# Conditioning products of an inference step: from fp32 with the weight matrix stationary to fp32r parts with the weight matrix moving

## The edit

Each of the 32 units becomes one half of the contraction (4 of 8 blocks) for 256 columns of the conditioning matrix. The small operand is stationary now: 4 columns, the hi parts and the lo parts of the two conditions. The matrix moves, 256 columns a product, once as a hi part and once as a lo part, so a unit is again 8 products. Their result is 4 rows of 256; ScalarE copies it to SBUF after every second unit, TensorE transposes it in two pieces, ScalarE copies these, and VectorE adds the hi and lo results at the end. ScalarE makes the hi part of each unit (`ada_split`), VectorE the lo part (`ada_lo_part`, 128 x 1,024 elements) at fixed places of its program. The products no longer stand spread over a step but in its token groups: behind each k of the last group of both u tiles, and in tiles 3 and 7 (i = 0: 2, 4, 6, 8) of `q_half`.

TensorE:

```diff
-            def ada_part(x, k):
-
-                if k == 0:
-                    if x % 8 == 0 and x >= 16:
-                        pe.wait_ge(q.adaU_ok, x // 8 - 1)
-                    pe.wait_ge(ada_in[x % 2], 16 * (2 + x // 2 + 1))
-                b, col = ada_at(x)
-                last = mm(ps[:, b, col:col + 2], ada_w[:, x % 2, k, :], cs[:, k, :], k == 0, k == KT - 1)
-                if k == KT - 1:
+            def ada_rows_turn(ch):
+
+                pe.wait_ge(q.adaU_ok, 2 * ch + 1)
+                for m in range(2):
+                    last = pe.transpose(ps[:, 6 + ch % 2, 256 + 4 * m:260 + 4 * m], row_s[0:4, m * P:(m + 1) * P], ident[0:4, 0:4])
+                last.then_inc(q.ada_used, 1)
+            def ada_part(x, step):
+
+                k, part = divmod(step, 2)
+                if step == 0:
+                    if x % 2 == 0 and x >= 2:
+                        ada_rows_turn(x // 2 - 1)
+                    if x % 2 == 0 and x >= 4:
+                        pe.wait_ge(q.adaU_ok, x - 2)
+                    pe.wait_ge(q.ada_lo, x + 1)
+                w = ada_h[:, k, :] if part == 0 else ada_l[:, x % 2, k, :]
+                last = mm(ps[0:4, ada_bank(x), 0:256], cs4[:, x % 2 * 4 + k, :], w, x % 2 == step == 0, x % 2 == 1 and step == 7)
+                if step == 7:
                     last.then_inc(q.ada_used, 1)
...
-                               between=lambda k: ada_among(ada_unit_of(i, e), KT * g + k, 1, 3))
+                               between=lambda k: ada_part(4 * i + e, k) if g == NTG - 1 else None)
...
-                        if i == 0 and t < 4:
-                            ada_among(t // 2, t % 2 * KT + k, 1, 2)
-                        elif t < 8:
-                            ada_among(ada_unit_of(i, 2 + t // 4), t % 4 * KT + k, 1, 4)
+                        if ada_q_piece(i, t) is not None:
+                            ada_part(ada_q_piece(i, t), k)
```

ScalarE (`ada_after(x)` follows `u_out(i, e)` and the tiles of `q_out` that have a unit):

```diff
+            def ada_split(x):
+
+                if x:
+                    act.wait_ge(q.ada_used, ada_done(x - 1))
+                act.wait_ge(ada_in[x % 2], 16 * (2 + x // 2 + 1))
+                copy(ada_h[:, :, :], ada_w[:, x % 2, :, :]).then_inc(q.ada_hi, 1)
...
+            def ada_after(x):
+
+                if x + 1 < 32:
+                    ada_split(x + 1)
+                if x % 2 == 0 and x >= 2:
+                    ada_mods(x // 2 - 1)
+                if x % 2:
+                    ada_rows(x // 2)
+                if x + 2 < 32:
+                    ada_load(x + 2)
```

VectorE:

```diff
+            def ada_lo_part(x):
+
+                dve.wait_ge(q.ada_hi, x + 1)
+                dve.tensor_tensor(ada_l[:, x % 2, :, :], ada_w[:, x % 2, :, :], Fv(ada_h[:, :, :]), ALU.subtract).then_inc(q.ada_lo, 1)
+            ADA_AFTER = {i: {0: 0, 3: 1, 5: 2, 7: 3, 8: 4} if i == 0 else {0: 4 * i + 2, 4: 4 * i + 3, 8: 4 * i + 4} for i in range(0, KT, 2)}
             for i in range(KT):
                 h, g = divmod(i, 2)
+                if i:
+                    ada_lo_part(4 * i + 1)
                 if g:
-                    taps_u(i, range(CW))
+                    taps_u(i, range(1))
+                    ada_lo_part(4 * i + 2)
+                    taps_u(i, range(1, 12))
+                    ada_lo_part(4 * i + 3)
+                    taps_u(i, range(12, 27))
+                    if i + 1 < KT:
+                        ada_lo_part(4 * i + 4)
+                    taps_u(i, range(27, CW))
                 else:
                     for t in range(NT):
                         rotate(h, t)
+                        if t in ADA_AFTER[i]:
+                            ada_lo_part(ADA_AFTER[i][t])
                         taps_u(i, range(2 * t, 2 * t + 2))
                     taps_u(i, range(2 * NT, CW))
```

## The computation

```python
def adaln(cond, w, b):
    return jax.nn.silu(cond.astype(jnp.float32)) @ w.astype(jnp.float32) + b.astype(jnp.float32)

mod_ctx = adaln(c_ctx[None], ada_w, ada_b)        # ada_w: (1024, 6144)
mod_lat = adaln(c,           ada_w, ada_b)

sh1, sc1, g1, sh2, sc2, g2 = jnp.split(mod, 6, axis=-1)
h = rms_norm(x, n1_pre) * (1 + sc1) + sh1
proj = h @ w_in            # q, k, v, g_ret, u_a, u_b, gate_ret, gate_conv; w_in: (1024, 8192)
u = depthwise_conv(u_a * jax.nn.sigmoid(u_b), cdw_w, cdw_b)    # width 31
# ... retention, projections, then g1, sh2, sc2, g2 are used
```

## The kernel as it stood

| what | value |
| --- | --- |
| time, median of 3 runs | 2193.71 us (2192.1 to 2196.99) |
| time of the profiled execution | 2195.91 us |
| its span in the profile | 2193.8 us |
| PE busy | 2137.7 us, 97% of the span |
| DVE busy | 1608.9 us, 73% |
| ACT busy | 784.2 us, 36% |
| POOL busy | 966.8 us, 44% |
| chain that ended last, share of PE | 89% |
| granted TensorE clock, mean | 0.992 of full speed |
| PE busy, 260 to 340 us | 80.00 of 80.00 us |
| DVE busy, 260 to 340 us | 66.42 of 80.00 us |
| fp32 conditioning products, matmul records in the stage | 512, first at 97.1, last at 724.3 us |

### Its profile

One profiled execution on the slowest core, in us unless ns is written; L12 is line 12 of the kernel. 1 busy time (PEld: TensorE's weight loads), 2 busy tenths in 40 slices (PEclk: granted clock), 3 DMA queues, 4 the chain that ended last, 5 costly groups with the idle time before them and its releaser, 6 DMA issues.

```text
span 2193.8 us, 31486 instructions
## 1 busy us (share of the span) xinstructions
PE 2137.7 (97%) x12411; PEld 1960.5 (89%) x12411; DVE 1608.9 (73%) x1826; ACT 784.2 (36%) x1326; POOL 966.8 (44%) x619
## 2 busy tenths in 40 slices
PE   6899999999999899999999999999999999999998
PEld 3888988988988899999899998889999999978886
DVE  3689589589589477787446536699898989766775
ACT  3401201201201256665548233244343333334342
POOL 1313423423423356665382220046656656565653
PEclk9999999999999999999999999999999999999999
DMA  9333333442332445555464344212232323375653
GB/s 297 115 121 102 118 124 99 126 123 93 126 109 93 145 153 172 163 157 156 162 212 147 125 168 144 96 41 80 70 82 61 91 61 91 108 296 183 200 181 127
DMA packets 246578, 291.77 MB, mean 133 GB/s; under 512 B 12225, under 2 KB 198945, under 8 KB 246433
## 3 DMA queue, kind: packets, MB, share of 16 engines
q1 hardware_dynamic: 178385, 221.33, 31.8%
q10 hardware_dynamic: 66640, 63.72, 9.0%
q0 software_dynamic: 1408, 4.72, 0.5%
HBM read 222.71 MB, written 67.01 MB: 132 GB/s over the span
## 4 chain that ended last, share of the span: by engine, by line
PE 89%; DVE 4%; DMA 3%; ACT 2%; POOL 1%; issue 1%; SPq 1%; ACTq 0%; DVEq 0%; POOLq 0%
PE ps L953 87%; DVE f_cv L2566 1%; DMA r_raw<-rT_d 1%; DVE T_raw L2526 1%; PE ps L1163 1%; DMA ada_p<-in_ada_w 1%; DVE A_lo L2198 1%; POOL O_lo L2099 0%; PE ps L1211 0%; DMA kv<-qkvg_d 0%; DMA g_raw<-g_d 0%; DMA sh_row<-gain_d 0%; DVE A_hi L2197 0%; POOL f_cv L2104 0%; PE ps L1296 0%
## 5 line engine op out<-in xcount | busy, mean ns | idle before, releaser
L2241 DVE SCALAR_TENSOR_TENSOR conv_y<-u_in,VC,conv_y 128x1167 f32<-128x1167 f32 x240 | 395.9, 1649 | 7.4
L1960 POOL TENSOR_TENSOR Wa_lo<-W_raw,Wa_hi 128x1024 fp32r<-128x1024 f32 x58 | 143.1, 2475 | 394.7 <-ACT Wa_hi L1419 394.5
L953 PE MATMUL ps<-A_hi,Wa_hi 128*128 128x384 f32 x768 | 272.4, 355 | 8.1 <-DVE A_lo L2198 7.3
L953 PE MATMUL ps<-A_hi,Wa_lo 128*128 128x384 f32 x768 | 260.2, 339 | 0.0
L953 PE MATMUL ps<-A_lo,Wa_hi 128*128 128x384 f32 x768 | 260.0, 339 | 0.0
L2566 DVE SCALAR_TENSOR_TENSOR f_cv<-f_in,VF,f_cv 128x1023 f32<-128x1023 f32 (+1 forms) x176 | 216.3, 1279 | 4.3 <-ACT f_cv L1847 2.6
L1960 POOL TENSOR_TENSOR D_lo<-F_raw,D_hi 128x1024 fp32r<-128x1024 f32 x66 | 162.3, 2462 | 100.6 <-ACT D_hi L1419 100.6
L2603 DVE TENSOR_TENSOR g_lo<-g_raw,g_hi 128x384 fp32r<-128x384 f32 x66 | 139.1, 2116 | 81.1 <-ACT g_hi L1419 80.9
L2099 POOL TENSOR_TENSOR O_lo<-E,O_hi 128x512 fp32r<-128x512 f32 x80 | 130.0, 1625 | 151.9 <-ACT O_hi L1419 151.9
L953 PE MATMUL ps<-Wb_hi,A_hi 128*128 128x512 f32 x432 | 179.7, 416 | 0.0
L2099 POOL TENSOR_TENSOR O_lo<-F_raw,O_hi 128x512 fp32r<-128x512 f32 x68 | 113.0, 1664 | 146.4 <-ACT O_hi L1419 146.4
(11 more groups left out here) (286 smaller groups left out, 5569.1 us busy)
## 6 DMA issues: line engine op xcount, KB each, us to landing
F_raw<-in_ffn_w_down SPq DMA_DIRECT2D x66, 512.0 KB, 3.7
F_raw<-in_ffn_w_up SPq DMA_DIRECT2D x44, 512.0 KB, 6.3
qt<-qkvg_d SPq DMA_DIRECT2D x36, 512.0 KB, 3.7
W_raw<-in_w_in SPq DMA_DIRECT2D x32, 512.0 KB, 5.3
W_raw<-in_w_in SPq DMA_DIRECT2D x64, 256.0 KB, 3.1
ada_w<-in_ada_w ACTq DMA_DIRECT2D x30, 512.0 KB, 4.3
g_d<-f_cv SPq DMA_DIRECT2D x22, 576.0 KB, 3.6
g_raw<-g_d SPq DMA_DIRECT2D x66, 192.0 KB, 3.7
```

Of the source, the lines that this page charges most:

```text
L953: return pe.matmul(out, l, r, start=start, stop=stop)
L1960: return pool.tensor_tensor(dst, x, Fv(hi), ALU.subtract)
L2241: dve.scalar_tensor_tensor(out=y, in0=x, scalar=tap, in1=y, op0=ALU.mult, op1=ALU.add).then_inc(q.conv_step, 1)
```

## A guess before measuring

TensorE sets the pace: odd u tiles 42 us more, transposes 5 us, 22 us saved elsewhere, so about 25 us more, plus perhaps 1 to 2 us of clock per stand; forecast 2224 us, 2207 to 2241 for 8 in 10.

## Timing with the edit

The kernel now needs 1.9% more time.

The changed kernel takes 2234.39 us (median of 4 runs, 2232.9 to 2239.68), the kernel before, measured with it, 2195.35 us (4 runs, 2192.1 to 2199.73). The ratio is 1.0192, 95% interval [1.0174, 1.021]: 39 us slower.

A forecast was written before the change was run, and what follows sets the result against it.

The forecast's parts named there:

- The step that bore it: Odd steps: unit 4i+1's lo part waits behind VectorE's last 13 taps; TensorE wants it at about 336 us, gets it about 348.
- The sum of TensorE's work: TensorE's conditioning: old products 58 us, new ones 31 us, 32 small transposes some 5 us; alone 22 us less.
- the four stands of 12 us: TensorE idle some 12 us for VectorE's lo part in each of the four odd steps; odd u tiles 42 us more.
- The idea that TensorE's new work is no cheaper: Rival from the experiments, no chance given: new products, transposes and subtractions cost the loss; without lo parts 2195 us or more.
- the other lo parts come just in time: VectorE's lo parts other than the late one in each odd step: ready when TensorE wants them, so no stands.
- The clock term: TensorE after each odd-step stand: a lower clock may add 1 to 2 us each.

## Looking back

### Why the prediction was right

**The main cause.** The change made the kernel 39 us slower (2234.4 against 2195.4 us) because the lo part of one unit of the conditioning matrix in each of the four odd steps stood behind the last 13 taps of VectorE's previous step. TensorE stood 10.5 to 10.9 us for it each time, and ran at half clock for some 5 us behind it. With only these four subtractions moved nine taps forward, and VectorE's work unchanged, the kernel took 2188.5 us, 0.2% less than the kernel before measured beside it (2192.4 us). Eight of each 10.5 us come from GpSimd: with its four weight subtractions at the start of each odd step cut to 16 of 1,024 columns, the taps behind the last rotation took 22.1 instead of 30.1 us, the stands fell to about 2.5 us, and the kernel took 2198.8 us.

**The step that bore it held.** The prediction laid TensorE's need and VectorE's order on one time axis: the lo part was wanted 21.8 us after the end of the last q tile and would be there 33.8 us after it. In the trace of the changed kernel it was wanted 22.8 us after it (328.5 to 351.3) and was there after 33.2 us. The stand was 10.5 us, where 12 were forecast: TensorE came 1.0 us later, and VectorE was 0.6 us earlier, since a subtraction takes 1.22 us and not up to 2.

**The sum of TensorE's work held.** Forecast: old products 58 us, new ones 31 us, transposes 5 us, together 22 us less. (With the four stands of 12 us and before the clock, these terms give 26 us more time; the prediction, which rounded as it went, has 25.) With VectorE's lo parts left out, the stage was 23.2 us shorter than before and the kernel 20 us faster (2172.4 against 2192.4 us). The 23.2 us hold everything that the products and transposes cost between large products, so the terms were right in sum; one by one they were not measured. The idea that TensorE's new work is no cheaper falls.

**One step failed: "the other lo parts come just in time".** Apart from the four late ones they do from step 1 on. In step 0 the four units cost 10.3 us of stands. For three of them the lo part stands behind the rotation of q tile t while TensorE wants it in tile t + 1; a rotation (2.2 us) and a subtraction (1.2 us) can't fit into no time. The first one also waited 2.7 us for ScalarE and then took 3.3 us instead of 1.2. It shows in the program itself: later even steps put the lo parts after rotations 0 and 4 for tiles 3 and 7, step 0 after 3, 5 and 7 for tiles 4, 6 and 8.

**The clock term was too small.** The prediction gave 1 to 2 us to the lower clock behind each long stand and nothing behind any other. Behind the stand in step 3 large products start every 0.32 instead of 0.174 us; twelve of them and four conditioning products took 4.7 us instead of about 2.6. The granted clock was 1.00 (2.4 GHz) up to the stand and 0.50 (1.2 GHz) from 361.7 to 366.6 us; what came between was TensorE's idle time. The Trainium skill, "TensorE: Matmul & The Clock Gate", Part 1, says that the throttled state is the default and activity releases it; the trace agrees, the half rate ends some 5 us after TensorE resumes. The other three long stands were followed by 4.6 to 5.3 us at 0.50. Of the four short stands in step 0, three were followed by about 3.4 us at 0.50 (104 to 107, 134 to 138 and 151 to 155 us), and one, of 2.75 us up to 119.04 us, by none: the clock stayed at 1.00 to 129 us. In all, TensorE was busy 14.7 us longer in the stage than without lo parts on VectorE; the time at 0.50 adds up to some 30 us, and half of that, 15 us, is what half clock would lose (an estimate). That leaves nothing over for another cause. About 10 us of them belong to the four long stands and 5 us to step 0.

**The balance.** The stage is 44.0 us longer: 52.5 us of stands and 14.7 us more, less 23.2 us saved. Outside it, a 6.3 us wait for the first value part behind step 7's taps is new (VectorE was through with them at 772.4 us, TensorE had nothing left to do from 766.7 us on; in the kernel before, it did not stand there), and the stage of the profiled execution began 7.3 us earlier than before (90.5 against 97.8 us). With smaller differences behind the stage they leave 39. In the three kernels of the experiments, which have the same startup, it began at 95.0 to 96.6 us. In them and in the kernel before, TensorE stood 2 us just before (up to 85.6 to 88.4 us), and the granted clock from 85 to 90 us was 0.50 to 0.87; in the changed kernel's profiled execution it did not stand there and the clock was 1.00. Why, no run shows; it may be this execution's own. So it was in part luck that the forecast of 2224 us came so close: the missed step (some 10 us of stands and 5 us of clock), a clock term behind the long stands about 4 us too small, and the 6.3 us behind the stage come to some 25 us more, against 6 us less for the long stands, 7 us less for the early start, and smaller differences.

### What to carry to other kernels

When work of an in-order engine becomes something that the pacing engine waits for, its place in that engine's program can count more than its cost: write down when the consumer wants it and what stands ahead of it, for every unit and for the first step by itself. Ask too what runs beside it: here GpSimd's subtractions stretched VectorE's taps by 8 us at that place. Put such an operation as soon behind its own last input as the order allows; four subtractions of 1.2 us were worth some 43 us by their place alone (from 39.0 us slower than the kernel before to 3.9 us faster). An engine that is busy 73 to 75% of the time can still be 10 us late at one place.

### What the runs showed of the hardware

- A tap (128 x 1,167, two SBUF inputs) takes 1.45 us alone and 3.47 us while GpSimd subtracts 128 x 1,024, and three of the four subtractions beside the taps then take 3.5 us each (10.51 / 3) instead of 2.4. The two engines seem to take turns: one tap for each subtraction, with little overlap. With the subtractions thinned, 15 taps took 22.07 instead of 30.10 us. The Trainium skill, "SBUF — State Buffer", section "SBUF: two separate sides", says that a VectorE operation with two SBUF inputs and a GpSimd operation that reads SBUF exclude each other for a whole instruction; the durations agree with it, but whether the lock is what makes them so, no run here shows.
- The first tap of a step (a multiply and add with one SBUF tensor) can be hit harder: it took 6.42 us at 372.75 us beside GpSimd's work, and 0.89 us at 352.59 us in the kernel with the one lo part moved, where GpSimd's subtractions began only after it (354.15 us). GpSimd's subtractions beside the long one took their usual 2.4 us (4.75 us for two, from 373.78 us). No run took this apart.
- A stand can cost more than its length, but not every one does. Behind four stands of 10.5 to 10.9 us TensorE ran 4.6 to 5.3 us at half clock (0.50), some 2.5 us lost each. Behind three of four stands of 2.2 to 2.8 us in step 0 it ran about 3.4 us at half clock, some 1.7 us lost each, and behind the fourth at full clock. With GpSimd's subtractions thinned, the four stands of the odd steps (2.4 to 2.9 us) were followed by 10 us at 1.00 each.
